# Attention of two of four prompt tiles moved between the expert gathers of a one-layer decoder step

### Which function is being tuned?

```python
for i in range(S // ATTN_BLOCK):                      # 4 prompt tiles of 128 queries
    q0 = i * ATTN_BLOCK
    L = q0 + ATTN_BLOCK
    s = (einsum('bqhd,bkhd->bhqk', q_nope[:, q0:L], k_nope[:, :L])
         + einsum('bqhr,bkr->bhqk', q_rope[:, q0:L], k_rope[:, :L])) * scale
    s = where(kpos[None, :] <= qpos[:, None], s, -inf)
    outs.append(einsum('bhqk,bkhd->bqhd', softmax(s), v[:, :L]))
...
merged = (g[:, :, 0] * (pool_y @ w_pool_out) + g[:, :, 1] * (mla_o @ w_mla_out)
          + g[:, :, 2] * (mem_o @ w_x_out))
h = x + merged @ w_o
...
a = gelu(einsum('cd,ckd->ck', hc, peer_u[ic]))        # peer_ffn on rmsnorm(h), ic: 128 experts a token
out = einsum('ck,ckd->cd', gc * a, peer_v[ic])
```

### What was edited?

Attention of prompt tiles 3 and 4 (16 latent and 8 memory heads) leaves the front and becomes background units between gathers 44 and 107, one every 1.8 gathers, on PSUM banks 4 to 7; its causal mask is added by a matmul with the identity instead of by VectorE. The tensors that hold all tokens are split into a pair, one half for each part, so that memory comes free at other times. Places of the gathers get a table (number of the landing semaphore, address in KB, first and last gather that may use it, what the first use waits for): six places at gathers 0 to 3, more as the query products of part 0 end, 11 at gathers 34 to 119, 14 from 120, 11 again from 265, 17 from 400. Part 1 gets weight buffers of its own (115.75 KB), its merge units come at gathers 116 to 231, and its residual rows are loaded after the second weight pair of the merge rather than after its end.

```diff
-RING = 14
+ALL = 4096
+SLOT_AT = [(0, 37, 0, ALL, None), (1, 159, 0, ALL, None), (2, 195.5, 0, ALL, None),
+           (3, 144, 0, 34, None), (4, 148, 0, 34, None), (5, 152, 0, 34, None),
+           (6, 163, 4, ALL, 12), (7, 167, 4, ALL, 12), (8, 171, 6, ALL, 14), (9, 175, 6, ALL, 14),
+           (10, 179, 8, ALL, 16), (11, 183, 8, ALL, 16), (12, 20, 10, ALL, 16), (13, 24, 10, ALL, 16),
+           (3, 66.5, 120, 250, "att"), (4, 79, 120, 265, "att"), (5, 83, 120, 265, "att")]
+SLOT_AT += [((3, 4, 5, 14, 15, 16, 17)[i], 115.75 + 4 * i, 400, ALL, 32) for i in range(6)]
+RING = 1 + max(slot[0] for slot in SLOT_AT)
...
+ATT = [("mla", q, h, P * (q + 1)) for q in range(2) for h in range(H)]
+ATT += [("mem", q, h, MEM) for q in range(2) for h in range(XH)]
+FRONT = len(ATT)
+ATT += [("mla", q, h, P * (q + 1)) for q in range(2, 4) for h in range(H)]
+ATT += [("mem", q, h, MEM) for q in range(2, 4) for h in range(XH)]
...
+def assign_slots():
+
+    ready, last, uses = [0] * len(SLOT_AT), [None] * RING, [0] * RING
+    slot_of, turn_of, before = [], [], []
+    for s, (kind, n, e) in enumerate(ORDER):
+        i = min((k for k in range(len(SLOT_AT)) if SLOT_AT[k][2] <= s < SLOT_AT[k][3]), key=lambda k: (ready[k], k))
+        flag = SLOT_AT[i][0]
+        slot_of.append(i)
+        turn_of.append(uses[flag])
+        before.append(last[flag])
+        ready[i] = s + 8 if kind == "u" else PLACE["v", n, e | 3] + 10
+        last[flag], uses[flag] = s, uses[flag] + 1
+    return slot_of, turn_of, before
...
-    ticks = [24 + 3 * h for h in range(2 * MERGE)]
-    ticks += [172 + 4 * r for r in range(12)]
-    ticks += [222 + 3 * t for t in range(3)]
-    ticks += [234 + 4 * t for t in range(3)]
-    ticks += [252 + 7 * j for j in range(QJ + 2)]
+    ticks = [44 + 18 * i // 10 for i in range(ATT_TICKS)]
+    ticks += [116 + 245 * h // 100 for h in range(2 * MERGE)]
+    ticks += [234 + 28 * r // 10 for r in range(12)]
+    ticks += [267 + 2 * t for t in range(3)]
+    ticks += [276 + 3 * t for t in range(3)]
+    ticks += [287 + 57 * j // 10 for j in range(QJ + 2)]
...
-            for m in range(MPAIRS):
+            for m in range(2):
                 load_merge(1, m)
-            for q in range(3):
+            sp.wait_ge(at_xm, len(GROUPS))
+            sp.dma_start(hall_b[:], x_prompt[0, 2 * P:4 * P].rearrange("(t p) d -> p t d", p=P)).then_inc(ld_hall, 16)
+            sp.dma_start(hall[TILES - 1][0:NS], x_sample.rearrange("b t d -> (b t) d")).then_inc(ld_hall, 16)
+            for m in range(2, MPAIRS):
+                load_merge(1, m)
+            for q in range(4):
                 load_wo(1, q)
-            sp.wait_ge(mg_mm, 2 * MERGE)
...
-                if s >= RING:
-                    was, pn, pe = ORDER[s - RING]
-                    if was == "u":
-                        pool.wait_ge(u_free, u_count(pn, pe))
-                    else:
-                        pool.wait_ge(v_free, v_quads(pn, pe))
+                gate = FIRST_IN.get(s)
+                if gate == "att":
+                    pool.wait_ge(at_pv, len(ATT))
+                    pool.wait_ge(at_tm, len(ATT))
+                    pool.wait_ge(at_xm, len(GROUPS))
+                elif gate is not None:
+                    pool.wait_ge(pq_mm, gate)
+                if BEFORE[s] is not None:
+                    wait_freed(pool, u_free, v_free, BEFORE[s])
...
+            def late_scores(u):
+                kind, q, h, L = ATT[u]
+                b = 4 + u % 2
+                if u >= FRONT + 2:
+                    pe.wait_ge(at_exp, u - 1)
+                if kind == "mla":
+                    pe.matmul(bank[:, b, 0:L], tile_of(qT, q + 1)[0:QD, h], kT[0:QD, h, 0:L], start=True, stop=False)
+                    pe.matmul(bank[:, b, L - P:L], eye, mask, start=False, stop=True).then_inc(at_mm, 1)
+                else:
+                    pe.matmul(bank[:, b, 0:L], tile_of(qxT, q + 1)[:, h], mkT[:, h], start=True, stop=True).then_inc(at_mm, 1)
...
+            def late_heads():
+
+                pe.wait_ge(pq_ev, QJ)
+                pe.wait_ge(sc_ev, QJ)
+                pe.wait_ge(krk_done, 2)
+                for i in range(ATT_TICKS):
+                    if i - 5 in LAST_OF:
+                        late_out(LAST_OF[i - 5])
+                    if i - 3 in UNIT_AT:
+                        late_values(UNIT_AT[i - 3])
+                    if i - 2 in UNIT_AT:
+                        late_turn(UNIT_AT[i - 2])
+                    if i in UNIT_AT:
+                        late_scores(UNIT_AT[i])
+                    yield
...
-            bg = Background(part(1))
+            bg = Background(in_turn(late_heads(), part(1)))
...
+            def late_max(u):
+                kind, _, _, L = ATT[u]
+                dve.wait_ge(at_mm, u + 1)
+                link(dve.reduce_max(nmax0[:, u:u + 1], bank[:, 4 + u % 2, 0:L], AX_X))
+                ts(nmax[:, u:u + 1], nmax0[:, u:u + 1], -(MLA_SCALE if kind == "mla" else MEM_SCALE), None,
+                   ALU.mult).then_inc(at_max, 1)
```

More of the change, by code:

```diff
@@ L1 @@
 from contextlib import ExitStack
+from itertools import chain as in_turn
 import concourse.bass as bass
@@ L55, in cols, with tile_of @@
     return slice(SEQ, NT) if t == 0 else slice((t - 1) * P, t * P)
-def slot(t):
-    return (t - 1) % TILES
+def tile_of(pair, t):
+    first, second = pair
+    if t == 0:
+        return second[:, :, 2 * P:2 * P + NS]
+    return (first if t < 3 else second)[:, :, (t - 1) % 2 * P:(t - 1) % 2 * P + P]
 STREAM = [("qkv", 0, 256), ("qkv", 256, 256), ("qkv", 512, 160),
@@ L103, with last_in, wait_freed @@
 PLACE = {entry: s for s, entry in enumerate(ORDER)}
+def assign_slots():
[10 more added lines that the diff above has]
+    return slot_of, turn_of, before
+SLOT, TURN, BEFORE = assign_slots()
+FLAG = [SLOT_AT[i][0] for i in SLOT]
+FIRST_IN = {SLOT.index(i): SLOT_AT[i][4] for i in set(SLOT)}
+def last_in(kb):
+    return max(s for s, i in enumerate(SLOT) if SLOT_AT[i][1] == kb)
+def wait_freed(engine, u_free, v_free, s):
+    kind, n, e = ORDER[s]
+    if kind == "u":
+        engine.wait_ge(u_free, u_count(n, e))
+    else:
+        engine.wait_ge(v_free, v_quads(n, e))
 PARTS = ((0, 256, (0, 1)), (256, 288, (2, 3, 4)))
@@ L109, with att_groups, late_attention @@
 LAG = 4
-def background_ticks():
-    ticks = [24 + 3 * h for h in range(2 * MERGE)]
-    ticks += [172 + 4 * r for r in range(12)]
-    ticks += [222 + 3 * t for t in range(3)]
-    ticks += [234 + 4 * t for t in range(3)]
-    ticks += [252 + 7 * j for j in range(QJ + 2)]
+def att_groups():
+    out = []
+    for n, (kind, q, h, _) in enumerate(ATT):
+        if h == 0:
+            out.append([kind, q, n, n])
+        out[-1][3] = n
+    return out
+GROUPS = att_groups()
+GROUP_OF = {n: g for g, (_, _, a, b) in enumerate(GROUPS) for n in range(a, b + 1)}
+FRONT_GROUPS = GROUP_OF[FRONT]
+def late_attention():
+    start, tick = {}, 0
+    for g in range(FRONT_GROUPS, len(GROUPS)):
+        for u in range(GROUPS[g][2], GROUPS[g][3] + 1):
+            start[u] = tick
+            tick += 1
+        tick += 2
+    return start, tick + 4
+START_OF, ATT_TICKS = late_attention()
+UNIT_AT = {tick: u for u, tick in START_OF.items()}
+LAST_OF = {START_OF[GROUPS[g][3]]: g for g in range(FRONT_GROUPS, len(GROUPS))}
+def background_ticks():
+    ticks = [44 + 18 * i // 10 for i in range(ATT_TICKS)]
[4 more added lines that the diff above has]
+    ticks += [287 + 57 * j // 10 for j in range(QJ + 2)]
     return ticks
@@ L245, in hybrid_step, with pair @@
         unew = at(19.25, [PG, NS])
[L247 to L252, removed]
+        def pair(first, second, n):
+            return at(first, [n, 2 * P]), at(second, [n, 2 * P + NS])
+        xnT = pair(20, 28, DK)
+        pyT = pair(37, 41, 4)
+        moT = pair(45.5, 53.5, 4)
+        xoT = pair(49.5, 58, 4)
+        qxT = pair(62.5, 66.5, 4)
+        qT = pair(71, 79, H)
+        mask = at(4.75, [P])
         cT = at(88, [2, NT])
@@ L312, in hybrid_step @@
         otm = at(154, [2, 512])
[L314 to L323, removed]
+        WHERE = (163, 115.75)
+        wmg = [at(kb, [2, 12, 2 * P]) for kb in WHERE]
+        wo = [at(kb, [3, DK, 256]) for kb in WHERE]
+        wpq = [at(kb, [3, DK, 2 * P]) for kb in WHERE]
+        mgT = [at(105, [DK, 256]), at(140, [DK, 288])]
+        sig = at(92, [2, 288])
+        qp = at(203.5, [2, 288])
+        hall_b = at(150, [2, D])
+        hall = [at(62.5, [D]), at(71, [D]), hall_b[:, 0], hall_b[:, 1], at(199.5, [D])]
+        hn = [at(kb, [D]) for kb in (75, 88, 66.5, 75, 88)]
         hnT = xnT
-        sc_a, sc_b = at(78.5, [2, QJ, NKEY]), at(49, [QJ, NKEY])
-        sc_s = at(105, [4, NKEY])
-        scores = [sc_a[:, 0], sc_a[:, 1], sc_b, sc_a[:, 0]]
+        sc = [at(kb, [QJ, NKEY]) for kb in (45.5, 105, 79)]
+        sc_s = at(113, [4, NKEY])
+        scores = [sc[0], sc[1], sc[2], sc[0]]
         keysT = at(94.5, [2, P])
@@ L330, in hybrid_step @@
```

(122 more changed lines are left out.)

102 lines of the change are left out of this document (49 added, 53 removed).

### What did one profiled run look like?

How to read it: one execution, slowest core, us unless ns; L and a number is a source line. 1 busy time by engine, 2 the same in 40 slices (tenths; PEclk the granted TensorE clock), 3 DMA queues, 4 the chain that set the end, 5 groups by cost and what they waited for, 6 DMA issues and landing times.

```text
span 2215.8 us, 22237 instructions
## 1 busy us (share of the span) xinstructions
PE 1360.5 (61%) x6926; PEld 795.6 (36%) x6926; DVE 1196.3 (54%) x2874; ACT 406.1 (18%) x1229; POOL 1107.6 (50%) x1225
## 2 busy tenths in 40 slices
PE   7997777999987678877477633333333333333344
PEld 5885544778876445544144300000000000000011
DVE  2104324521128986556775766866866766866511
ACT  2213222530012220201122111011011011111000
POOL 0003520000005555556666777777777777777774
PEclk9998989899998889888688865556555656566568
DMA  7213652125439999999999999999999999999997
GB/s 213 77 63 104 167 162 89 46 67 164 146 111 369 363 352 395 396 395 367 393 401 399 404 401 401 405 407 406 406 404 405 406 396 401 409 395 409 396 410 310
DMA packets 269164, 687.35 MB, mean 310 GB/s; under 512 B 36039, under 2 KB 119912, under 8 KB 269039
## 3 DMA queue, kind: packets, MB, share of 16 engines
q0 software_dynamic: 161792, 579.94, 66.9%
q1 hardware_dynamic: 107255, 106.00, 15.0%
HBM read 681.84 MB, written 4.18 MB: 310 GB/s over the span
## 4 chain that ended last, share of the span: by engine, by line
DMA 34%; PE 31%; DVE 11%; POOL 9%; issue 7%; SPq 5%; DVEq 2%; ACT 1%; POOLq 0%; ACTq 0%
PE bank L676 20%; DMA arena<-in_peer_v_dram,arena 14%; DMA arena<-in_peer_u_dram,arena 14%; POOL arena L641 9%; PE bank L1152 7%; DVE arena L1904 6%; DVEq L1813 2%; PE bank L672 2%; SPq L512 1%; SPq L516 1%; SPq L513 1%; DMA arena<-in_x_sample_dram 1%; DMA arena<-in_w_pool_out_dram 1%; DMA arena<-in_w_x_out_dram 1%; DMA arena<-in_w_mla_out_dram 1%
## 5 line engine op out<-in xcount | busy, mean ns | idle before, releaser
L1152 PE MATMUL bank<-arena 128*32 128x512 f32 x2176 | 438.7, 948 | 716.1 <-DMA arena<-in_peer_v_dram,arena 716.0
L1904 DVE CUSTOM_DVE_ANT_0 arena<-arena,bank 128x1024 f32<-128x1024 f32 x544 | 654.0, 1220 | 355.8 <-DMA arena<-in_peer_u_dram,arena 340.8
L641 POOL DMA_INDIRECT arena<-in_peer_u_dram,arena x544 | 520.4, 957 | 580.6 <-DVE arena L1850 362.6
L676 PE MATMUL bank<-arena 128*128 128x256 f32 (+7 forms) x2940 | 710.3, 400 | 63.3 <-DVE arena L1782 23.7
L641 POOL DMA_INDIRECT arena<-in_peer_v_dram,arena x544 | 517.0, 950 | 272.5 <-PE bank L1152 138.6
L676 PEld LDWEIGHTS bank<-arena 128*128 128x128 f32 (+2 forms) x2940 | 546.6, 195 | 237.3 <-issue 81.5
L1152 PEld LDWEIGHTS bank<-arena 128*32 128x32 f32 x2176 | 87.7, 147 | 1033.6 <-issue 1033.2
L1186 ACT ACTIVATE arena<-bank 128x256 f32<-128x256 f32 (+12 forms) x322 | 125.5, 419 | 461.4 <-PE bank L1139 158.8
L672 PE MATMUL bank<-arena 128*128 128x128 f32 (+4 forms) x766 | 120.7, 306 | 58.8 <-DMA arena<-in_cache_k_rope_dram 17.5
L633 POOL DMA_DIRECT2D arena<-in_cache_kv_latent_dram x64 | 34.5, 539 | 227.8 <-issue 227.8
L672 PEld LDWEIGHTS bank<-arena 128*128 128x128 f32 (+4 forms) x766 | 101.5, 159 | 93.6 <-issue 47.8
(11 more groups left out here) (158 smaller groups left out, 832.6 us busy)
## 6 DMA issues: line engine op xcount, KB each, us to landing
arena<-in_w_in_dram SPq DMA_DIRECT2D x30, 1024.0 KB, 7.0
arena<-in_w_peer_q_dram SPq DMA_DIRECT2D x16, 1024.0 KB, 15.7
arena<-in_peer_u_dram,arena POOLq DMA_INDIRECT x544, 6.7
arena<-in_peer_v_dram,arena POOLq DMA_INDIRECT x544, 6.5
arena<-in_cache_kv_latent_dram POOLq DMA_DIRECT2D x64, 128.0 KB, 2.4
arena<-in_cache_kv_latent_dram SPq DMA_DIRECT2D x64, 128.0 KB, 2.2
arena<-in_w_o_dram SPq DMA_DIRECT2D x8, 1024.0 KB, 10.5
arena<-in_cache_mem_k_dram SPq DMA_DIRECT2D x8, 512.0 KB, 4.2
```

The lines of the kernel that those rows point to most:

```text
L641: pool.indirect_dma_start(out=ring[s % RING], out_offset=None, in_=table[0], in_offset=IndirectOffsetOnAxis(ap=ix, axis=0)).then_inc(land[ ...
L676: last = pe.matmul(dst, lhs(k), rhs(k), start=(k == 0), stop=(k == n - 1))
L1152: last = pe.matmul(bank[32 * j:32 * j + 32, c], zw[:, n % 2, QW // 4 * j + m], ring[at_slot[j] % RING][:, c * 512:(c + 1) * 512], start=(f ...
L1904: dve.tensor_tensor_reduce(ring[s % RING], ring[s % RING], h_dot, 1.0, 0.0, ALU.mult, ALU.add, act_a[:, n % 2, k:k + 1]).then_inc(u_free, 1)
```

### What were the times without the change?

| | before |
|---|---|
| median of 3 runs | 2219.11 us (2217.36 to 2221.39) |
| profiled execution, its own time | 2217.5 us |
| its span | 2215.8 us |
| TensorE matmul busy | 1360.5 us (61%) |
| VectorE busy | 1196.3 us (54%) |
| GpSimd busy (issues the gathers) | 1107.6 us (50%) |
| ScalarE busy | 406.1 us (18%) |
| DMA moved | 687.35 MB, mean 310 GB/s |
| of it the gather queue | 579.94 MB, 66.9% of 16 engines' span |

### What did the forecast say?

The prediction took the front's length to be on the path and the gather stage to be bound by DMA at 404 GB/s; -47 + 15 + 7 = -25 us gave 2194 us, between 2168 and 2222 us.

### Did it help?

The edit cost 0.99% of the run time.

The changed kernel takes 2239.57 us (2236.5 to 2244.53) against 2218.24 us: ratio 1.0099, 95% interval 1.0084 to 1.0113, so it is 21 us slower, a loss of 1% that is clear of the noise. The profiled execution took 2239.65 us, its span is 2237.6 us.

What follows compares the result with a forecast made beforehand.

Steps and rivals of the forecast that it cites:

- The front gets 47 us shorter: Front, before the gathers: attention of prompt tiles 3 and 4 leaves it, so the gathers start 47 us earlier.
- The bytes stay as they are, so the 47 us stay won except where the gathers are held up.: Gather stage, bound by DMA at 404 GB/s: same bytes, so -47 us stays except at two hold-ups, 15 and 7 us.
- The waits at the start cost 15 us: Gather 10: waits for part 0's last query product, near 710 us instead of 680 us; 15 of 30 us counted.
- Late attention costs 7 us of VectorE work: 760 to 820 us, VectorE busy: some 9 of 24 late heads at about 0.8 us each, 7 us; later heads meet room.
- The rival, eleven places for 2249 us.: Gathers 34 to 119 and 265 to 399: eleven places cost 0.25 us per gather, 55 us in all; slower had 0.18.
- Seventeen places from gather 400 count as 0.: Late gathers: the seventeen places were counted as 0, with DMA full.

### Why was the prediction wrong?

The prediction was 2194 us, range 2168 to 2222 us, faster; the kernel takes 2239.57 us, 21 us slower.

**Main cause.** The front gives up 45.8 us, as predicted, but from the first gather to the end the kernel takes 67.6 us longer (1616.1 against 1548.5 us in the two traces). The largest part, 27.5 us, is the background of part 1 set later and denser, above all its weight loads. The kernel before ran many of them in gathers 0 to 107 (13.46 MB there, 2.25 MB after the change), in part in DMA time that the gathers couldn't use: with the background moved away in the kernel before, 7.9 MB less were loaded there, 19 us at 404 GB/s by estimate, but the gathers ran only 10.6 us ahead. In the changed kernel those gathers leave the DMA engines unused for 50 us instead of 7 us (the waits and the attention add to it), and the loads come later, where they displace gathers: from gather 107 to 287 the weight queue moves 9.4 MB more, which is 23 us at 404 GB/s by estimate, of the 37 us lost there. Little makes up for it afterwards, as the later gathers run at a DMA share of 1.03 (1.02 before). Three single runs and the two traces size the parts:

| part | measured | how |
|---|---|---|
| front shorter | -45.8 us | first gather in the two traces |
| later and denser background of part 1 | +27.5 us | that schedule alone in the kernel before |
| waits of gathers 6, 8 and 10 | +18.7 us | those waits alone in the kernel before |
| late attention between gathers | +17.5 us (21.8 counted from the first gather) | the changed kernel without it |
| sum | +18 to +22 us | measured +21 us, interval +19 to +25 us |

The sum agrees more closely than its parts allow: by their intervals the schedule alone costs 24 to 34 us and the waits alone 14 to 23 us, and the schedule was tried with its first two weight pairs still loaded early. The other changes (earlier residual rows, own weight buffers, the table of places as it is) weren't tried one by one.

Point by point:

- **The front gets 47 us shorter.** Right: the first gather came 45.8 us earlier.
- **"The bytes stay as they are, so the 47 us stay won except where the gathers are held up."** This step failed, and with it the forecast. The bytes are equal (687.35 MB in both), but they help only if they move at times when the DMA would otherwise stand idle. In gathers 32 to 63 VectorE sets the pace, and before the change the weight loads filled the gap: a share of 0.90 and 335 GB/s. With the background moved 92 gathers later those 60 us had a share of 0.80 and 295 GB/s, and the kernel was 11.9 us slower. With half a merge unit every 2.45 gathers instead of 3 and the units behind it closer too, it was 27.5 us slower: TensorE stands longer at units whose weights haven't landed (34.0 us against 10.7 us), with `v` rows behind it. The prediction had no term for this. Without it, the other three parts as measured come to -10 us, near 2209 us and inside the stated range. That the loss from spacing is 15.6 us is the difference of two runs; the spacing wasn't tried by itself in the changed kernel. The changed kernel's own trace, from 834 to 1090 us, shows the same cause on another path (waiter, what it waited for, us in total, times, longest): TensorE waits for merge weights, VectorE for the merge products, and GpSimd for places whose `u` rows VectorE hasn't read.

```profile
PE bank L753 <- DMA arena<-in_w_pool_out_dram: 15.7, 3, 6.9
PE bank L753 <- DMA arena<-in_w_x_out_dram: 14.5, 3, 8.1
DVE arena L1973 <- PE bank L753: 35.0, 7, 10.7
POOL arena L715 <- DVE arena L2100: 78.7, 41, 10.1
```

- **Sharing of the DMA engines.** The Trainium skill's page "DMA: Bandwidth & Descriptors", section "Issuing engines are not separate DMA queues", says that DMAs from the scalar, sync and gpsimd engines run on the same 16 DMA engines and interleave. The trace agrees: in gathers 32 to 63 of the kernel before, the gathers took 73.6% of the 16 engines' time and the weight loads 15.9%, together the 0.90 and 335 GB/s, and with the loads moved away the same 32 gathers leave a fifth of the DMA time unused.
- **The waits at the start cost 15 us, half of the 30 us by which gather 10 is late.** Right in mechanism, a little small in size: in the kernel before, those waits alone cost 18.7 us. Gather 10 came 23.2 us late and only 5.8 us were made up.
- **Late attention costs 7 us of VectorE work, for 9 of its 24 heads; the later heads meet a VectorE with room.** Mis-sized, and the second half is wrong: the attention costs 17.5 us, nearly all of it lost after gather 64. VectorE had little room there: it was busy 52.40 of 63 us before the change. With 20 of the 24 maxima in that stretch its work grows from 47.78 us (without the late attention) to 62.0 us, more than the 56 us that the stretch took without it. The rest is waiting across engines that run in program order, 12.4 us for scores. Once, 32 small copies on ScalarE (7.19 us, part of the gathers' own work) stood in front of a copy that an attention unit needed, and VectorE stood 8.38 us at the unit's maximum with landed rows unread.
- **The rival, eleven places for 2249 us.** Close to the measured time, but not for its reason: in the kernel before, eleven places cost 4.7 us over all 1,088 gathers when each gather gets the place that is expected to come free first, as in the changed kernel. Eleven in turn cost 361 us, with GpSimd waiting 293.4 us between 1300 and 2300 us for places that hold `v` rows, against 52.7 us with fourteen: a place whose `v` row waits for its group of four stops all gathers behind it.
- **Seventeen places from gather 400 count as 0.** Nearly: from gather 400 to 1000 the changed kernel gained 10 us on the kernel before (408 GB/s against 404 GB/s), and gave most of it back by the end, from +13 us at gather 1000 to +21 us.

### What carries over to other kernels?

Before work is moved between stages, read in each stage which engine sets the pace and what fills the DMA in the meantime: background loads are nearly free in a stretch paced by an engine (gathers 32 to 63 took 60.1 us with the background there and 57.5 us with it moved away) and displace other transfers in one paced by the DMA. A background unit that passes through several in-order engines can cost more than its own work, so look for long runs of small instructions in front of any of its steps. A ring with two kinds of users of different lifetime should hand out the place that is expected to come free first; with eleven places that was worth 355 us here (2579.88 against 2224.96 us).

### What did the runs show of the hardware?

TensorE's granted clock was 0.50, its lower level of 1.2 GHz, over the 60 us in which the moved background left it without a matmul. In the late attention of the changed kernel a pair of 512-column score matmuls took 2.02 us after waits on ScalarE had left TensorE with gaps of 0.58 to 1.37 us, and 1.02 us some 5 us later, after work with hardly a gap:

```profile
773.91 2.02 PE L1153 MATMUL bank<-arena 96*128 96x512 f32 x2
779.15 1.02 PE L1153 MATMUL bank<-arena 96*128 96x512 f32 x2
```

The Trainium skill's page "TensorE: Matmul & The Clock Gate", section "What's actually happening", has 1.2 GHz as the idle state and 2.4 GHz as the busy one, and the two durations agree with that factor of two. The slow clock held nothing up where TensorE had little to do: without the late attention gathers 64 to 107 ran at clock 0.50, with TensorE busy 14.57 of 56 us and the DMA at 381 GB/s.

More gathers in flight mostly waited longer here. The profile's page gives the median time from issue to landing of a `u` gather as 6.7 us with fourteen places and, for the changed kernel:

```profile
arena<-in_peer_u_dram,arena POOLq DMA_INDIRECT x544, 13.4
```

In the stretch with seventeen places alone (1324 to 2000 us) it is 14.7 us, against 6.4 us before the change (1300 to 2000 us). Rate times landing time over 0.524 MB gives, as an estimate, 11 gathers in flight instead of 5, and the rate rose by 1% only, from 404 to 408 GB/s. Number and order of the places changed together here; eleven places by the same rule, in the kernel before, had 7.3 us and 406 GB/s (1400 to 2000 us).
